# Rotary queries of two heads in one tile, latent casts on ScalarE, one modulation piece loaded ahead

**Profiler page.** How to read it: one execution, slowest core, us unless ns; L and a number is a source line. 1 busy time by engine, 2 the same in 40 slices (tenths; PEclk the granted TensorE clock), 3 DMA queues, 4 the chain that set the end, 5 groups by cost and what they waited for, 6 DMA issues and landing times.

```text
span 481.9 us, 9256 instructions; the slowest of 8 cores (477.2 to 481.9 us)
## 1 busy us (share of the span) xinstructions
PE 444.5 (92%) x3004; PEld 239.4 (50%) x3004; DVE 315.1 (65%) x515; ACT 253.8 (53%) x393; POOL 101.6 (21%) x198
## 2 busy tenths in 40 slices
PE   1559999999999799999999999999999999999993
PEld 0124456545443356556554344744443566566582
DVE  2238318857575969997437626657665999996477
ACT  3500049431427858888327767131327888885442
POOL 0630020711517112222403000000316122222000
PEclk9959989999999989999999999999999999999997
DMA  7999999998459999999977974234049799999027
GB/s 192 223 167 171 175 186 155 166 188 122 76 88 137 166 170 196 178 197 187 114 131 125 149 142 88 45 109 89 0 88 142 139 191 183 196 184 173 0 102 250
DMA packets 118751, 69.66 MB, mean 145 GB/s; under 512 B 104220, under 2 KB 106908, under 8 KB 117040
## 3 DMA queue, kind: packets, MB, share of 16 engines
q0 software_dynamic: 11760, 32.29, 42.1%
q1 hardware_dynamic: 106944, 36.77, 39.6%
HBM read 69.35 MB, written 6.82 MB: 158 GB/s over the span
## 4 chain that ended last, share of the span: by engine, by line
PE 77%; DVE 7%; DMA 7%; issue 4%; ACT 3%; SPq 1%; POOL 0%; DVEq 0%; ACTq 0%; POOLq 0%
PE psS L470 18%; PE psO L614 9%; PE psS L588 8%; PE psS L627 8%; PE psS L593 8%; PE psO L470 5%; PE psS L547 3%; DMA work<-w_mod 3%; DMA xT_s<-xT 2%; PE psS L411 2%; PE psS L539 1%; PE psS L326 1%; DVE xT_s L1209 1%; DMA work<-work 1%; PE psO L547 1%
## 5 line engine op out<-in xcount | busy, mean ns | idle before, releaser
L1165 DVE TENSOR_SCALAR_CACHE_REDUCE work<-psS 128x1536 f32<-128x1536 f32 x64 | 111.8, 1754 | 18.9 <-PE psS L593 8.4
L470 PE MATMUL psS<-hT,ring 128*128 128x512 bf16 x432 | 101.8, 382 | 1.6 <-ACT hT L753 1.2
L833 ACT ACTIVATE work<-work,lowest 128x1536 bf16<-128x1536 f32 x52 | 81.4, 1567 | 5.6 <-DVE work L1165 5.0
L588 PE MATMUL psS<-knT,qnT 128*128 128x512 bf16 x192 | 73.5, 383 | 4.0 <-ACT hT L823 1.9
L593 PE MATMUL psS<-krall,qrT 68*128 68x512 bf16 x192 | 73.5, 383 | 0.0
L470 PEld LDWEIGHTS psS<-hT,ring 128*128 128x128 bf16 x432 | 41.5, 98 | 51.2 <-issue 4.9
L614 PE MATMUL psO<-work,hT 128*128 128x256 bf16 x384 | 47.7, 274 | 2.2 <-DMA work<-work 2.2
L614 PEld LDWEIGHTS psO<-work,hT 128*128 128x128 bf16 x384 | 37.5, 98 | 14.0 <-issue 3.1
L627 PE MATMUL psS<-mixT,ring 128*128 128x512 bf16 x176 | 39.6, 379 | 0.0
L1408 POOL TENSOR_TENSOR work<-work,mixT 128x256 f32<-128x256 f32 x32 | 21.5, 671 | 80.1 <-ACT work L840 80.1
L790 ACT ACTIVATE mixT<-psS,bias 128x512 bf16<-128x512 f32 x13 | 8.4, 690 | 49.6 <-DVE bias L928 42.6
(11 more groups left out here) (204 smaller groups left out, 695.8 us busy)
## 6 DMA issues: line engine op xcount, KB each, us to landing
ring<-w_in POOLq DMA_DIRECT2D x9, 1024.0 KB, 14.0
xT_s<-xT SPq DMA_DIRECT2D x8, 512.0 KB, 9.7
ring<-w_out POOLq DMA_DIRECT2D x4, 1024.0 KB, 9.6
work<-w_mod POOLq DMA_DIRECT2D x13, 256.0 KB, 11.3
mslot<-w_mod POOLq DMA_DIRECT2D x13, 256.0 KB, 14.9
ring<-w_in POOLq DMA_DIRECT2D x4, 512.0 KB, 11.9
ckvT_out<-work SPq DMA_DIRECT2D x4, 512.0 KB, 5.5
ring<-w_mod POOLq DMA_DIRECT2D x8, 256.0 KB, 10.9
```

The costliest lines, as they stand in the source:

```text
L470: ins = e.matmul(psG[b], slot[:, k * w + off:k * w + off + 128], hT[:, k, hsl(half)], start=(k == 0), stop=(k == 7))
L588: e.matmul(psG[b], qnT[h][:, t * 128:(t + 1) * 128], knT[h][:, c * 512:(c + 1) * 512], start=True, stop=False)
L833: e.activation(out=prob[u % 5], in_=ssb[u % 2], func=AF.Exp, scale=-1.0, bias=lowest[:, u % 4:u % 4 + 1], accum_out=sums[:, u % 4:u % 4 + ...
L1165: e.tensor_scalar(out=ssb[u % 2], in0=psS[u % 2][:, :], scalar1=1.0, scalar2=None, op0=ALU.mult, op1=ALU.min, accum_out=lowest[:, u % 4:u ...
```

**Old kernel.**

- time, median of 3 runs: 485.17 us (482.61 to 486.47)
- profiled execution, time / span of its slowest core: 483.48 / 481.9 us
- TensorE busy: 444.5 us (92%)
- VectorE busy: 315.1 us (65%)
- ScalarE busy: 253.8 us (53%)
- 92 to 143 us, preparation of layer 0: TensorE / VectorE / ScalarE busy: 51.00 / 32.68 / 16.28 us
- 322 to 359 us, preparation of layer 1: the same: 37.00 / 24.75 / 9.48 us
- TensorE's longest wait in 154 to 172 us, for a transposed tile of probabilities: 2.2 us
- layer 1: ScalarE's gate of the third head starts / VectorE's second latent cast starts / TensorE's tile that takes the gate's bank starts: 295.93 / 299.68 / 300.50 us

**Task.**

```python
shift, scale, gate = jnp.split(mod, 3, axis=-1)          # mod = silu(c) @ w_mod[l] + b_mod[l]
h = rmsnorm(x, g_norm) * (1.0 + scale[:, None]) + shift[:, None]
cq, ckv_raw, kr, g_mla, px, g_pool, cb, cc, ch, g_conv = jnp.split(h @ w_in, offs, axis=-1)
q = (rmsnorm(cq, g_q) @ w_uq).reshape(B, L, 4, 192)      # 4 heads: 128 without position, 64 rotary
q_nope, q_rope = q[..., :128], q[..., 128:]
ckv = rmsnorm(ckv_raw, g_kv)                             # latent, 256 wide
q_rope, kr = apply_rope(q_rope, cos[:, None], sin[:, None]), apply_rope(kr, cos, sin)
kv = (concat([ctx_ckv, ckv]) @ w_ukv)                    # 512 + 1024 keys
attn = softmax((q_nope k_nope + q_rope k_rope) * 192 ** -0.5) v
mixed = concat([silu(g_mla) * attn, silu(g_pool) * pool_mix(px), silu(g_conv) * cb * short_conv(cc * ch)])
y = x + gate[:, None] * (mixed @ w_out)

def apply_rope(x, cos, sin):
    x1, x2 = x[..., :32], x[..., 32:]
    return concat([x1 * cos - x2 * sin, x2 * cos + x1 * sin])
```

**Modification.** A rotary query tile holds two heads for one half: first halves of both heads, then second halves of both, 128 rows with no doubled columns. So the query weight shrinks from 1024 to 768 columns, and there are four such tiles in a layer in place of eight. VectorE multiplies all 128 rows by cosines in one operation, then each 64 rows by sines in one operation that writes to the other 64 partitions, and adds in pieces of 32 rows, two for each head. The rotary key, whose tile has its 32-row pieces doubled, goes through the same function. The table of cosines and sines has 128x2x1024 numbers in place of 128x1024. The bf16 casts of the key latents are ScalarE's, at the norms' step of its list. The third of the seven modulation pieces has a buffer of its own and is loaded earlier, at the last pooling input tile. The bank counter is set to 0 ahead of the output projection.

```diff
-        prep.append(("qn" if i % 2 == 0 else "qr", h, half))
+        if i % 2 == 0:
+            prep.append(("qn", h, half))
+        elif h % 2 == 0:
+            prep.append(("qr", h // 2, half))
...
-        cs = sb("cs_s", (128, T), F32)
-        wq = sb("wq", (128, 3, 1024), BF)
+        cs = sb("cs_s", (128, 2, T), F32)
+        wq = sb("wq", (128, 3, 768), BF)
...
+        mextra = sb("mextra", (128, 1024), BF)
...
-        ropeA, ropeB = work[0:64, W_ROPE:W_ROPE + 512], work[0:64, W_ROPE + 512:W_ROPE + 1024]
+        ropeA, ropeB = work[:, W_ROPE:W_ROPE + 512], work[:, W_ROPE + 512:W_ROPE + 1024]
...
-        mramp = [[wq[:, i, 0:1024] for i in range(3)] +
+        wqflat = wq[:, :, :].rearrange("p k n -> p (k n)")
+        mramp = [[wqflat[:, 0:1024], wqflat[:, 1024:2048], mextra[:, :]] +
...
+                banks.turn = 0
                 wout(l, 0, 0, 6)
...
+                    elif step[0] == "norms":
+                        for i in range(2):
+                            for s, v in at("act", ("ckvn", l, i), ("v", l - 1, 11) if l else None):
+                                e.wait_ge(s, v)
+                            e.activation(out=ckvall[:, i, 512:NKEY], in_=ckvT[:, i, :], func=AF.Copy).then_inc(
+                                sig("a_kv", ("ckvall", l, i)), 1)
...
-            def rope(tile, half, out, made, shift=None):
+            def rope(tile, half, outs, shift=None):
...
-                for out1, rows, name in ((ropeA, slice(0, 64), "a"), (ropeB, slice(64, 128), "b")):
-                    free = [("free", tile)] if name == "b" else []
+                for out1, rows, i, part in ((ropeA, slice(0, 128), 0, "a"), (ropeB[0:64, :], slice(64, 128), 1, "b"),
+                                            (ropeB[64:128, :], slice(0, 64), 1, "c")):
+                    made = [("rope part", tile, part)] + ([("free", tile)] if part == "c" else [])
                     if shift is None:
-                        e.tensor_tensor(out=out1, in0=ps[rows, :], in1=cs[rows, hsl(half)],
-                                        op=ALU.mult).then_inc(sig("d_rope", made + (name,), *free), 1)
+                        e.tensor_tensor(out=out1, in0=ps[rows, :], in1=cs[rows, i, hsl(half)],
+                                        op=ALU.mult).then_inc(sig("d_rope", *made), 1)
...
-                e.tensor_tensor(out=out, in0=ropeA, in1=ropeB, op=ALU.add).then_inc(sig("d_rope", made), 1)
+                for out, r, made in outs:
+                    for low, r1 in ((0, r), (32, 64 + r)):
+                        e.tensor_tensor(out=out[low:low + 32, :], in0=ropeA[r1:r1 + 32, :], in1=ropeB[r1:r1 + 32, :],
+                                        op=ALU.add).then_inc(sig("d_rope", made), 1)
...
-                    for s, v in at("dve", ("ckvn", l, i), ("v", l - 1, 11) if l else None):
-                        e.wait_ge(s, v)
-                    e.tensor_copy(out=ckvall[:, i, 512:NKEY], in_=ckvT[:, i, :]).then_inc(
-                        sig("d_norm", ("ckvall", l, i)), 1)
...
+            def load_extra(l):
+
+                for s, v in at("pool", ("ramp", l - 1) if l else None):
+                    e.wait_ge(s, v)
+                ll, j = ramp_pieces(l)[2]
+                e.dma_start(out=mramp[l][2], in_=dr["w_mod"][ll, j]).then_inc(sig("mramp2", ("wmod", ll, j), by=16), 16)
...
                         if l == 0:
                             pool_consts()
                             load_kr(0)
+                        load_extra(l)
...
-            e.dma_start(out=cs[:, :], in_=dr["cs"][:, :]).then_inc(sig("cs", "cs", by=16), 16)
+            e.dma_start(out=cs[:, :, :], in_=dr["cs"][:, :, :]).then_inc(sig("cs", "cs", by=16), 16)
```

More of the change, by code:

```diff
@@ L220, in build_once @@
     din("xT", (D, T)); din("cvec", (128, 8)); din("ctx_ckvT", (DEPTH, 256, 512)); din("ctx_krT", (DEPTH, 64, 512))
-    din("maskq", (4, T)); din("maskk", (4, NKEY)); din("cs", (128, T)); din("poolA", (128, 2176))
+    din("maskq", (4, T)); din("maskk", (4, NKEY)); din("cs", (128, 2, T)); din("poolA", (128, 2176))
     din("convfix", (128, 1)); din("ident", (128, 128))
     din("w_mod", (DEPTH, 24, 128, 1024)); din("b_modT", (128, DEPTH, 24)); din("g_normT", (128, DEPTH, 8))
-    din("w_in", (DEPTH, 128, 8 * IN_W)); din("g_qT", (128, DEPTH, 3)); din("w_uq", (DEPTH, 128, 3072))
+    din("w_in", (DEPTH, 128, 8 * IN_W)); din("g_qT", (128, DEPTH, 3)); din("w_uq", (DEPTH, 128, 2304))
     din("g_kvT", (128, DEPTH, 2)); din("w_ukv", (DEPTH, 128, 2048)); din("pool_w", (DEPTH, 4, 64, 64))
@@ L830, in exps @@
                                ("rec", l, (u - 4) // 2) if u > 3 else ("rec", l - 1, 15) if l else None,
-                               ("pool", l, 1, 3), ("qr", l, 3, 1), ("st", l, 0)):
+                               ("pool", l, 1, 3), ("qr", l, 1, 1), ("qn", l, 3, 1), ("st", l, 0)):
                     e.wait_ge(s, v)
@@ L968, in rope @@
                     e.wait_ge(s, v)
-                roped.append(made)
-                for out1, rows, name in ((ropeA, slice(0, 64), "a"), (ropeB, slice(64, 128), "b")):
-                    free = [("free", tile)] if name == "b" else []
+                roped.append(outs[-1][2])
+                for out1, rows, i, part in ((ropeA, slice(0, 128), 0, "a"), (ropeB[0:64, :], slice(64, 128), 1, "b"),
+                                            (ropeB[64:128, :], slice(0, 64), 1, "c")):
+                    made = [("rope part", tile, part)] + ([("free", tile)] if part == "c" else [])
                     if shift is None:
-                        e.tensor_tensor(out=out1, in0=ps[rows, :], in1=cs[rows, hsl(half)],
-                                        op=ALU.mult).then_inc(sig("d_rope", made + (name,), *free), 1)
-                    else:
[L976 to L979, removed]
+                        e.tensor_tensor(out=out1, in0=ps[rows, :], in1=cs[rows, i, hsl(half)],
+                                        op=ALU.mult).then_inc(sig("d_rope", *made), 1)
+                    else:
+                        e.scalar_tensor_tensor(out=out1, in0=ps[rows, :], scalar=shift[rows, :], in1=cs[rows, i, hsl(half)],
+                                               op0=ALU.add, op1=ALU.mult).then_inc(sig("d_rope", *made), 1)
+                for s, v in at("dve", ("rope part", tile, "c")):
                     e.wait_ge(s, v)
-                e.tensor_tensor(out=out, in0=ropeA, in1=ropeB, op=ALU.add).then_inc(sig("d_rope", made), 1)
+                for out, r, made in outs:
+                    for low, r1 in ((0, r), (32, 64 + r)):
+                        e.tensor_tensor(out=out[low:low + 32, :], in0=ropeA[r1:r1 + 32, :], in1=ropeB[r1:r1 + 32, :],
+                                        op=ALU.add).then_inc(sig("d_rope", made), 1)
             def rope_key(l, half):
@@ L988, in rope_key @@
                 i = BIAS["kr", 0]
-                rope(tile, half, krT[:, hsl(half)], ("kr out", l, half), None if l else bias[:, i:i + 1])
+                rope(tile, half, [(krT[:, hsl(half)], 0, ("kr out", l, half))], None if l else bias[:, i:i + 1])
                 for s, v in at("dve", ("kr out", l, half), ("S", l - 1, NU - 1) if l else None):
@@ L1112, in small_tile @@
                 else:
-                    _, h, half = tile
+                    _, pair, half = tile
                     for s, v in at("dve", ("S", l - 1, NU - 1) if l else None):
                         e.wait_ge(s, v)
-                    rope(name, half, qrT[h][0:64, hsl(half)], ("qr out", l, h, half))
+                    rope(name, half, [(qrT[h][0:64, hsl(half)], 32 * (h % 2), ("qr out", l, h, half))
+                                      for h in (2 * pair, 2 * pair + 1)])
             def xn(l, c, half):
@@ L1313, in load_ramp @@
             def load_ramp(l):
-                for s, v in at("pool", ("qr", l, 3, 1), ("win used", l, 5)):
+                for s, v in at("pool", ("qr", l, 1, 1), ("qn", l, 3, 1), ("win used", l, 5)):
                     e.wait_ge(s, v)
                 for i, (ll, j) in enumerate(ramp_pieces(l)):
-                    e.dma_start(out=mramp[l][i], in_=dr["w_mod"][ll, j]).then_inc(
-                        sig("mramp%d" % i, ("wmod", ll, j), by=16), 16)
+                    if i != 2:
+                        e.dma_start(out=mramp[l][i], in_=dr["w_mod"][ll, j]).then_inc(
+                            sig("mramp%d" % i, ("wmod", ll, j), by=16), 16)
+            def load_extra(l):
[3 more added lines that the diff above has]
+                e.dma_start(out=mramp[l][2], in_=dr["w_mod"][ll, j]).then_inc(sig("mramp2", ("wmod", ll, j), by=16), 16)
             def late_pieces(a, b):
@@ L1582, in _rope_tables @@
         cos, sin = np.cos(ang).astype(np.float32), np.sin(ang).astype(np.float32)
[L1583 to L1587, removed]
+    cs = np.zeros((128, 2, L), np.float32)
+    for r in range(0, 128, 32):
+        cs[r:r + 32, 0] = cos.T
+        cs[r:r + 32, 1] = sin.T if r < 64 else -sin.T
     return cs
@@ L1594, in _win_columns @@
```

(8 more changed lines are left out.)

**After the run.** New time over old: 1.0066, so slower.

The changed kernel is slower by two thirds of a per cent: 487.25 us, median of 15 runs, against 483.56 us; the ratio to the kernel before is 1.0066, 95% interval [1.0049, 1.0083]. That is 3.2 us (2.4 to 4.0).

What follows compares the result with a forecast made beforehand. TensorE was taken to set the pace in both preparation stages, so work removed or waits added count in full. Terms -5.2 - 1 + 4.2 + 5 + 1.5 = +4.5 us gave 489.5 us, range 483 to 496.

Steps and rivals of the forecast that it cites:

- The main step: Layer 0 preparation: ScalarE's casts, ahead of its key tile copies, hold a bank; TensorE stalls 4.6 us, less 0.44 waited today.
- layer 1: Layer 1: the gates wait in the same way behind the casts and cost some 1.5 us.
- the later table: Layer 0 preparation: the doubled rotary table lands 3 to 8 us later and delays the same chain by 5 us.
- room behind the norms: VectorE's work grows 0.7 us per pair of heads and 1.4 us per rotary key; behind the norms it has room.
- The transposes: First transposes of layer 0, where TensorE waits 2.2 us: the ramp piece loaded ahead gives 1 us back.
- the gain expected of the packed tiles: Both layers' preparation: eight fewer rotary query tiles in all, 0.65 us each in TensorE's chain, save 5.2 us.
- The way to the other side: Doubled table lands in time, its 5 us fall away, transposes give back all 2.2 us; kernel ends near 483.5 us.

**Why the prediction was right, and which of its terms were not.**

The forecast was 489.5 us, 4.5 us more than the kernel before, which stood at 485.17 us then (0.9%). Measured was 487.25 us, 0.7% or 3.2 us over the kernel before. The main step was right; one of the sizes was far off, and that the sum still came near is in part luck.

**The main cause: the place of the casts in ScalarE's list.** The prediction said that the casts, ahead of the copies of the key tiles, would keep a PSUM bank from TensorE for 4.6 us. In the trace it was 4.1 to 5.0 us on the eight cores, 5.0 on four of them. That this is the cause, and not VectorE's longer work, was shown by moving the casts behind the copies within ScalarE's list and nothing else: the kernel then took 0.9913 times the time of before, where the change took 1.0066, some 7.4 us less. With the casts moved to ScalarE in the kernel before, and no other part of the change, it took 1.0114 times; with the whole change but the casts left on VectorE, 0.9968 times. ScalarE was idle for over five microseconds of this stretch; what it lacked was not time but the right to take the next instruction while the first waited. The Trainium skill, "PSUM — Partial Sum Buffer", section "Engine vs sequencer instructions", says that the queues of ScalarE, VectorE and GpSimd are strictly first in, first out; the trace agrees, with copies whose tiles were ready before 80 us and that ran at 91.42. In layer 1 the same order cost 1.3 us, where 1.5 us were forecast: there the casts also held back a load of the gates' function table of 1.28 us, which before had run while ScalarE was idle.

**The mis-sized term: 5 us for the later table.** The doubled table of cosines was to land 3 to 8 us later and to push the whole chain. It took 1.6 us longer to land (12.8 against 11.2 us), and its first use began at 72.11 instead of 71.71 us. The term is worth under 1 us: TensorE's wait at the bank was 4.1 and 4.3 us on the two cores where VectorE did not wait for the table, and 4.8 to 5.0 us on the six where it did. Twice the bytes did not take anything like twice the time.

**Terms that were missing.** Three, seen in the traces:
- The wait of 5.0 us lowers the granted clock to 0.50, and two groups of matmuls behind it take 2.3 us longer (1.5 to 3.0 us on the eight cores). Where the casts were moved behind the copies the clock stayed at 1.00. The Trainium skill, "TensorE: Matmul & The Clock Gate", section "Part 1: The HAM clock gate", says that an idle array falls to 1.2 GHz; the trace agrees with 0.50 after a wait of 5.0 us. A shorter wait of 2.28 us, with the casts put back on VectorE, also showed 0.66 in the stretch of 5 us behind it; on another core of that run a wait of 1.6 us left the clock at 1.00.
- VectorE did not have room behind the norms, as the prediction held. A tile of two heads keeps it for 2.13 + 2.82 = 4.95 us. One such tile falls just ahead of the first convolution's steps on VectorE and one between them; GpSimd's part ends at 142.3 us, ScalarE waits 7.91 us for it, and TensorE 1.5 us for ScalarE:

```profile
122.79 2.13 DVE L989 TENSOR_TENSOR work<-psO,cs_s 128x512 f32<-128x512 f32 x3
125.03 2.82 DVE L998 TENSOR_TENSOR qrT<-work 32x512 bf16<-32x512 f32 x4
...
140.19 2.12 POOL L1441 TENSOR_TENSOR mixT<-work,mixT 128x1024 bf16<-128x1024 f32 x1 [0.20 <-POOL work L1438]
...
142.41 0.69 ACT L805 ACTIVATE work<-psS,bias 128x512 f32<-128x512 f32 x1 [7.91 <-POOL mixT L1441]
...
143.24 1.89 PE L476 MATMUL psS<-hT,ring 128*128 128x512 bf16 x8 [1.50 <-ACT work L805]
```

  These are rows of the changed kernel. The wait of 1.5 us stands on every core of every run with two heads in a tile and on none without. So it comes with the packing, or with what came along with it (the table, the modulation piece); that it goes through the convolution is read from these rows and was not tried by itself.
- Four tiles fewer in a layer shift which bank each later tile takes. Before, the first scores of either layer waited 1.0 us for a copy of a value tile; this wait is in the run with the casts alone and in none with the packed tiles: 2.0 us gained, unforeseen. Rows before (the first two) and after, layer 0:

```profile
152.72 0.59 PE L514 MATMUL psS<-wkv,ckvall 128*128 128x512 bf16 x2
154.26 0.38 PE L588 MATMUL psS<-knT,qnT 128*128 128x512 bf16 x1 [0.95 <-ACT hT L823]
...
158.01 1.47 PE L520 MATMUL psS<-wkv,ckvall 128*128 128x512 bf16 x6
159.31 0.38 PE L594 MATMUL psS<-knT,qnT 128*128 128x512 bf16 x1
```

  The first scores always take the first bank. Before, the last value tile (x2) had just taken it; after, that tile stands four banks further on. The turn of the banks is read from the kernel and these rows and was not tried by itself.

**The transposes.** One microsecond was to come back from the modulation piece loaded ahead. TensorE's wait for the first transposes of layer 0 was 0.3 to 2.2 us on the eight cores before (mean 0.9) and 0.5 to 3.1 us after (mean 1.7). It differs more between cores than by the change, but no gain can be read, rather a loss: the mean was 2.2 us with the casts moved behind the copies and 2.3 us with the casts back on VectorE, both with the piece loaded ahead, and 1.4 us in the kernel before with ScalarE's casts alone. Why is open.

**The sum again**, from the traces: eight tiles of 0.65 us less (-5.2), the wait (+5.0, less 0.4 that was waited there before), the clock (+2.3), layer 1 (+1.3, forecast 1.5), the convolution and a wait of 0.3 us for a rotary tile (+1.8), the value tiles (-2.0): +2.8 us, where +3.2 (2.4 to 4.0) was measured. The later table is inside the wait of 5.0 us, and the transposes are left out. So the gain expected of the packed tiles did come (TensorE's busy time fell by 2.5 us, although it holds the 2.3 us of the lower clock), and the casts' place took it back and more.

**What was luck.** Of the forecast's sum of +4.5 us, 5 were the later table, which brought under 1. Without them it would have forecast about the time of before. The clock (+2.3), the convolution (+1.8) and the 1 us that the transposes did not give back, less the value tiles (-2.0), stood in for them by chance. The way to the other side that the forecast named (the table lands in time, the transposes give back all 2.2 us, the kernel ends near 483.5 us) came true in its first half, or nearly; these terms are why the time did not follow.

**What to carry to other kernels.**

Before an operation is moved to an engine that is idle much of the time, look at what stands behind it in that engine's list and when its input is ready: an operation that waits there stops everything behind it, and if that includes a copy that frees a PSUM bank, as here, TensorE stops as well. Here the same two casts, a few places further on in the same list, turned a loss of 0.7% into a gain of 0.9%. After a change that takes tiles away, follow the turn of the banks anew, since each later tile then waits for another reader.

**What was not expected of the hardware.**

- A load of twice the bytes into the same 128 partitions took 12.2 to 13.5 us on the eight cores, in place of 10.1 to 11.8 us, beside other loads.
- VectorE's time goes by the elements of a row, not by the rows: 32x512 took 0.681 us, 64x512 0.689 us and 128x512 0.687 us. Adding in pieces of 32 partitions costs a full operation for each piece (four in 2.82 us), and VectorE's busy time rose by 7.4 us although both casts of each layer had left it.
- A cast of 128x1024 from fp32 to bf16 took 0.69 us on VectorE and 1.06 us on ScalarE (two in 2.25 us).
